# Attention bias added on DVE instead of PE, weight rounding moved ahead on ACT, and a new opening, in a two-layer streaming encoder

## The chip, the cores and the metric

The kernel is one program on 1 core of one Trainium2 chip. The metric is device time in microseconds (us); the figure quoted for a kernel is the median of several runs. Engines: PE (TensorE), DVE (VectorE), ACT (ScalarE), POOL (GpSimd), SP (SyncE, which here only issues DMAs). ACT issues DMAs too.

## What is computed

One step of a two-layer encoder over 1088 tokens (1024 prompt tokens and 64 sample tokens), model width 1024, all in float32. The change touches layer 0's attention and the first norm:

```
def _diff_attend(q, k, v, lam, qpos, kpos, table):
    ...
    s = jnp.einsum('bhqmd,bhkmd->mbhqk', q2, k2).astype(jnp.float32) * (DK_A ** -0.5)
    s = s + t5_bias(qpos, kpos, table)[None, None]
    mask = (kpos[None, :] // CHUNK) <= (qpos[:, None] // CHUNK)
    s = jnp.where(mask, s, NEG)
    p = jax.nn.softmax(s, axis=-1)
    a = p[0] - lam * p[1]
    return jnp.einsum('bhqk,bhkd->bhqd', a.astype(v.dtype), v)

def _trunk(x, p, past, w):
    ...
        h = rmsnorm(x, w['attn_norm'][i])
        ...
            y, k, v = diff_attn(h, w['w_qkv_a'][i], ...)
        ...
        x = x + y
        y, cs = conv_ffn(rmsnorm(x, w['ffn_norm'][i]), ...)
        x = x + y
        x = x + ple(x, p[i], w['ple_norm'][i], w['w_ple_gate'][i], w['w_ple_proj'][i])
```

There are 8 heads, and two softmax maps per head. The relative-position bias is constant far from the diagonal, so the kernel adds it only to the last 256 columns of keys of a tile (192 for the sample tokens); the constant part drops out of the softmax. The same 256 columns carry the chunk mask, as a large negative number.

## The kernel before, in words

Each engine has its own list of instructions, written out by hand, and the lists meet only at semaphores (`wait_ge`, `then_inc`). Every product is made to float32 accuracy out of three fp32r matmuls: high by high, high by low, low by high (`three`, lines 944 to 948). So each operand is first rounded (`_hi`) and then subtracted to get the rest (`_lo`).

**Opening.** ACT's DMA list loads the identity, four blocks of 128 tokens, six small constants, and then the other blocks as their buffers come free (`load_tokens`, four buffers `xtok`). PE transposes each block (line 1005) and DVE copies it into `x` (line 1908). Then PE turns the rows of gains and filters (line 1015) and makes the bias rows of 8 heads, a matmul of 32 rows by 384 columns each (line 1023). The first norm follows: ACT squares `x` in 8 rows of 1088 columns (`square`, line 1454), DVE adds them one after the other into `acc` (`add_squares`, line 1862), and PE averages over partitions (`norm`, line 992). ACT makes the inverse root (`root`, lines 1467 and 1469), and DVE and ACT make the normalised, rounded activations (`first_normalised`, lines 1941 and 1932, with `first_high`, line 1522). POOL meanwhile rounds and splits the first head's weights (lines 791 and 793).

**Attention of layer 0.** There are 72 tiles: 8 heads of 9 tiles `t`, the tile of 128 queries against 128(t+1) keys for t below 8, and the sample tile (t = 8) with 576 keys. PE's list for tile n (`attention_a`) is: turn the probabilities of tile n-2 (`probabilities_a`, line 1049), scores of tile n (`scores_a`, lines 1098 and 1106), half of a projection for the next keys, queries or values (`qkv_job`, lines 946 to 948), values of tile n-2 (`values_a`, line 1125), turns of stored tokens and of the output, and the other half of the projection. Scores of tile n wait until ACT has made both exponentials of tile n-1, because they use the same PSUM banks. The bias is added on PE: the identity times the bias, once for the bias's high part and once for its low part, for both maps (line 1106):

```
for part in (bias_hi, bias_lo):
    last = pe.matmul(psf[:, 1024 * m + b0:1024 * m + c1], ident_r[:, :], part[:, b0 + o:c1 + o],
```

DVE then takes the maxima (`maximum_a`, line 1961), ACT the exponentials (`exponentials_a`, line 1546), DVE combines the two maps (`difference`, lines 1971, 1973, 1976), and so on.

**Weights of the next head.** There is one buffer, `qkv_raw`, for the three pieces of weights (keys, queries, values). In tiles 4, 5 and 6 of a head, ACT rounds one piece (`qkv_weights_high`, line 1583), POOL subtracts (`split_qkv`, line 793), and only then SP may issue the load of the next piece (`qkv_chunk`, line 486). PE needs the queries' piece of the next head in tile 6, the keys' in tile 7, the values' in tile 8 (`AT_STEP`).

## Time and profile before

| | |
|---|---|
| median of 3 runs | 3297.39 us (3294.71 to 3301.14) |
| profiled execution, its own time | 3300.32 us |
| span in the profile | 3298.5 us |
| mean granted clock of TensorE | 0.975 of full |
| PE, DVE, ACT, POOL busy | 94%, 61%, 34%, 30% of the span |
| opening up to the first scores | 0 to 68.65 us |
| attention of layer 0, up to its projection | 68.65 to 647.8 us |

How to read it: times in rows are us from the start of the span. The page gives whole-span shares; the timeline gives the instructions in order, with what ended the idle time before them in brackets; a row of windows gives the busy time of each engine in one stretch. "L1106" is line 1106 of the kernel. A mean in a group with several shapes mixes them, so durations are taken from groups of one shape.

### The profile page before, as it was taken

What the parts mean: (1) busy time and instruction counts of PE and PEld (TensorE: products, weight loads), DVE (VectorE), ACT (ScalarE), POOL (GpSimd) and SP (SyncE); (2) the same over time, 40 slices, a digit from 0 to 9 for tenths busy, and PEclk for the clock granted to TensorE, in tenths of its full rate; (3) what the DMA queues carried; (4) which work ended last, traced back from release to release, by engine and by line L of the source; (5) the groups of instructions that cost most, each with busy time, mean ns of one, the idle gap of its engine ahead of it and who ended that gap; (6) DMA issues with size and microseconds to landing.
All of it is one profiled execution on the core that took longest, in us unless ns stands there. A gap on an engine that the chain in (4) does not pass through costs nothing.

```text
span 3298.5 us, 50415 instructions
## 1 busy us (share of the span) xinstructions
PE 3113.0 (94%) x19213; PEld 2990.2 (91%) x19213; DVE 1996.6 (61%) x3103; ACT 1123.8 (34%) x2368; POOL 995.5 (30%) x601
## 2 busy tenths in 40 slices
PE   6999999898999999999987999999999999999997
PEld 5898999797999999999977888889899999999897
DVE  6555554426656566566776677762666666556765
ACT  3555554303222221222431566651422222222242
POOL 2222222231222222222333777753122222212231
PEclk7999999899999999999998999999999999999998
DMA  3122221411111111111103211131111111111111
GB/s 119 55 62 67 63 69 58 136 45 32 45 40 45 46 46 46 46 41 57 40 14 103 62 58 54 57 116 45 33 46 46 45 46 45 39 46 45 53 39 60
DMA packets 254797, 182.21 MB, mean 55 GB/s; under 512 B 26916, under 2 KB 237556, under 8 KB 254452
## 3 DMA queue, kind: packets, MB, share of 16 engines
q1 hardware_dynamic: 239576, 163.53, 16.4%
q10 hardware_dynamic: 15004, 15.54, 1.4%
q8 instruction: 166, 2.72, 0.3%
q14 instruction: 51, 0.42, 0.0%
HBM read 142.54 MB, written 36.50 MB: 54 GB/s over the span
## 4 chain that ended last, share of the span: by engine, by line
PE 78%; DVE 9%; issue 5%; ACT 4%; DMA 2%; POOL 2%; SPq 0%; DVEq 0%; ACTq 0%; POOLq 0%
PE ps L946 22%; PE ps L948 22%; PE ps L947 22%; PE ps L1237 2%; PE ps L1125 2%; PE ps L1098 2%; PE ps L1032 2%; PE ps L1049 1%; PE ps L1106 1%; DVE t L2038 1%; POOL t L793 1%; DVE t L1862 1%; DMA t<-in_w_qkv_a 1%; DVE t L1891 1%; ACT t L1609 1%
## 5 line engine op out<-in xcount | busy, mean ns | idle before, releaser
L946 PE MATMUL ps<-t,t 128*128 128x384 f32 (+1 forms) x4920 | 1648.3, 335 | 64.7 <-POOL t L793 10.9
L948 PE MATMUL ps<-t,t 128*128 128x384 f32 (+1 forms) x4920 | 1617.4, 329 | 0.0
L947 PE MATMUL ps<-t,t 128*128 128x384 f32 (+1 forms) x4920 | 1616.9, 329 | 0.0
L946 PEld LDWEIGHTS ps<-t,t 128*128 128x128 f32 x4920 | 932.9, 190 | 103.8 <-DVE t L1878 27.9
L947 PEld LDWEIGHTS ps<-t,t 128*128 128x128 f32 x4920 | 933.8, 190 | 0.3 <-issue 0.2
L948 PEld LDWEIGHTS ps<-t,t 128*128 128x128 f32 x4920 | 932.7, 190 | 0.0
L762 POOL TENSOR_TENSOR t<-t,t 128x1024 fp32r<-128x1024 f32 x181 | 473.9, 2619 | 1264.6 <-ACT t L1661 1261.2
L1852 DVE TENSOR_TENSOR t<-t,ps 128x384 f32<-128x384 f32 x528 | 260.1, 523 | 146.3 <-PE ps L948 144.3
L2131 DVE TENSOR_SCALAR t<-t 128x2 f32 (+1 forms) x88 | 16.8, 191 | 438.7 <-ACT t L1687 438.7
L1661 ACT ACTIVATE t<-t 128x1024 fp32r<-128x1024 f32 x130 | 138.0, 1061 | 413.8 <-PE ps L948 413.8
L1675 ACT ACTIVATE t<-ps 128x384 f32<-128x384 f32 x176 | 86.6, 493 | 502.7 <-PE ps L948 502.7
L899 POOL TENSOR_TENSOR t<-t,t 128x128 f32<-128x128 f32 (+5 forms) x144 | 162.4, 1149 | 102.4 <-DVE t L2330 100.8
L756 POOL TENSOR_TENSOR t<-t,t 128x1024 fp32r<-128x1024 f32 x51 | 105.1, 2060 | 277.3 <-PE ps L948 276.8
L2140 DVE SCALAR_TENSOR_TENSOR t<-t,t,t 128x1090 f32<-128x1090 f32 x88 | 165.5, 1880 | 9.0 <-DVE t L2137 0.3
L2137 DVE TENSOR_SCALAR t<-t,t 128x1090 f32<-128x1090 f32 x88 | 161.8, 1838 | 1.7
L1961 DVE TENSOR_REDUCE t<-ps 128x1 f32<-128x128 f32 (+5 forms) x144 | 102.6, 753 | 91.8 <-PE ps L1106 91.7
L2038 DVE TENSOR_TENSOR t<-ps,t 128x512 fp32r<-128x512 f32 (+1 forms) x184 | 115.6, 632 | 68.7 <-ACT t L1609 66.1
L1546 ACT ACTIVATE t<-ps,t 128x128 f32<-128x128 f32 (+5 forms) x144 | 105.7, 739 | 90.7 <-DVE t L1961 90.7
L1454 ACT ACTIVATE t<-t 128x1088 f32<-128x1088 f32 x56 | 62.3, 1112 | 217.9 <-DVE t L2099 162.3
L1032 PE MATMUL ps<-t,t 128*128 128x128 f32 x700 | 110.2, 276 | 26.0 <-DVE t L2250 22.0
L1609 ACT ACTIVATE t<-ps 128x512 fp32r<-128x512 f32 (+1 forms) x184 | 101.3, 551 | 94.1 <-PE ps L1032 90.8
L1237 PE MATMUL ps<-t,t 128*128 128x256 f32 (+1 forms) x656 | 118.8, 298 | 13.8 <-DVE t L2064 6.3
(162 smaller groups left out, 3429.8 us busy)
## 6 DMA issues: line engine op xcount, KB each, us to landing
t<-in_w_ffn_in SPq DMA_DIRECT2D x88, 512.0 KB, 3.8
t<-in_w_ffn_out SPq DMA_DIRECT2D x44, 512.0 KB, 3.3
t<-in_w_qkv_a SPq DMA_DIRECT2D x24, 512.0 KB, 3.8
t<-in_w_ple_gate SPq DMA_DIRECT2D x16, 512.0 KB, 3.8
out<-t SPq DMA_DIRECT2D x32, 192.0 KB, 2.1
t<-in_x_prompt ACTq DMA_DIRECT2D x8, 512.0 KB, 7.3
t<-in_w_o_a SPq DMA_DIRECT2D x8, 512.0 KB, 4.2
t<-in_w_q_b SPq DMA_DIRECT2D x8, 512.0 KB, 4.4
```

Source lines behind the costliest of these rows:

```text
L762: pool.tensor_tensor(w_lo[slot][:, :], w_raw[slot][:, :], w_hi[slot][:, :].bitcast(F32), ALU.subtract).then_inc(w_split, 1)
L899: pool.tensor_tensor(probs, probs, rz[:, c + m:c + m + 1].broadcast_to([P, w]), ALU.mult).then_inc(scaled, 1)
L946: pe.matmul(out, a_hi, b_hi, start=start, stop=False, skip_group_check=True)
L947: pe.matmul(out, a_hi, b_lo, start=False, stop=False, skip_group_check=True)
L948: return pe.matmul(out, a_lo, b_hi, start=False, stop=stop, skip_group_check=True)
L1032: m = pe.transpose(ps[:, bank, 128 * b:128 * b + rows], src, ident[0:rows, 0:rows])
L1237: mm = pe.matmul(ps[:, 6, 0:256], v_both[r:P, vi, :], part[r:P, k % 2, 256 * b:256 * b + 256], start=g == 0 and b == 0 and part is bT_hi, ...
L1661: act.activation(w_hi[slot], w_raw[slot], ACT.Copy).then_inc(w_high_act, 1)
L1852: dve.tensor_tensor(xs, xs, ps[:, 8 - banks + j % banks, 0:w], ALU.add).then_inc(add_done, 1)
L2038: dve.tensor_tensor(bT_lo[:, k % 2, 0:w], ps[:, 4 + k % 2, 0:w], bT_hi[:, k % 2, 0:w].bitcast(F32), ALU.subtract).then_inc(t_free, 1)
L2137: dve.tensor_scalar(dst, ub[:, 2:T + 4], col(88), col(132), ALU.mult, ALU.add).then_inc(conv_step, 1)
L2140: dve.scalar_tensor_tensor(dst, ub[:, 1:T + 3], col(44), dst, ALU.mult, ALU.add).then_inc(conv_step, 1)
```

## The change

1. The bias is no longer a pair of matmuls. DVE adds it to the scores in PSUM (`biased`), both maps, ahead of the maxima. POOL's rounding and subtraction of the bias go away, and only its masking stays (`mask_bias`); the bias gets two buffers, used in turn, and SP's load of one waits for the mask of the head before and for the maxima of the head before that.
2. In ACT's list, the rounding of a weight piece stands ahead of the tile's exponentials instead of at the tile's end. The first head's pieces are rounded by ACT instead of POOL, and each has a buffer of its own.
3. The opening: the constants are loaded first, then all tokens, into nine buffers. PE makes the bias rows first. Then, block by block, PE turns the tokens, DVE copies them, ACT squares them, POOL adds the two halves of the squares, and PE sums over partitions and over the rest (`first_sums`). The rows of gains are turned last. `norm(0)` and its eight squares and seven additions are gone.

```diff
@@ sync
+                raw, loaded = (qkv_raw, qkv_loaded) if h else (first_raw[kind], qkv_first[kind])
+                if h:
+                    sp.wait_ge(qkv_split, 3 * h + kind)
...
                 if h:
-                    sp.wait_ge(bias_split, h)
-                sp.dma_start(bias_raw, skewed(rel_dram, h)).then_inc(bias_loaded, 16)
+                    sp.wait_ge(bias_masked, h)
+                if h >= 2:
+                    sp.wait_ge(max_done, 18 * (h - 1))
+                sp.dma_start(bias[h % 2], skewed(rel_dram, h)).then_inc(bias_loaded, 16)
@@ gpsimd
-                if h:
-                    pool.wait_ge(qkv_high, j - 2)
-                else:
-                    pool.wait_ge(qkv_loaded, 16 * (j + 1))
-                    pool.tensor_tensor(qkv_hi[kind], qkv_raw, zero.broadcast_to([P, CHUNK]), ALU.add).then_inc(qkv_round, 1)
-                    pool.wait_ge(qkv_round, j + 1)
-                pool.tensor_tensor(qkv_lo[kind], qkv_raw, qkv_hi[kind].bitcast(F32), ALU.subtract).then_inc(qkv_split, 1)
+                raw = qkv_raw if h else first_raw[kind]
+                pool.wait_ge(qkv_high, j + 1)
+                pool.tensor_tensor(qkv_lo[kind], raw, qkv_hi[kind].bitcast(F32), ALU.subtract).then_inc(qkv_split, 1)
...
-            def split_bias(h):
+            def mask_bias(h):
                 pool.wait_ge(bias_loaded, 16 * (h + 1))
-                pool.memset(bias_raw[0:64, 192:256], NEG).then_inc(bias_masked, 1)
-                pool.wait_ge(bias_masked, h + 1)
-                if h:
-                    pool.wait_ge(s_done, 18 * h)
-                pool.tensor_tensor(bias_hi, bias_raw, zero.broadcast_to([P, 256]), ALU.add).then_inc(bias_round, 1)
-                pool.wait_ge(bias_round, h + 1)
-                pool.tensor_tensor(bias_lo, bias_raw, bias_hi.bitcast(F32), ALU.subtract).then_inc(bias_split, 1)
+                pool.memset(bias[h % 2][0:64, 192:256], NEG).then_inc(bias_masked, 1)
...
+            for b in range(9):
+                n = P if b < 8 else TS
+                pool.wait_ge(first_squared, 2 * b + 2)
+                if b >= 2:
+                    pool.wait_ge(first_summed, b - 1)
+                pool.tensor_tensor(sq_half[b % 2][:, :, 0:n], sq_block[b % 2][:, 0, :, 0:n], sq_block[b % 2][:, 1, :, 0:n],
+                                   ALU.add).then_inc(first_added, 1)
@@ tensor
+            def first_sums(b):
+                n, s, a = P if b < 8 else TS, b // 3, 128 * (b % 3)
+                if b == 0:
+                    pe.wait_ge(setup_g, 5)
+                    pe.wait_ge(rel_copied, 8)
+                pe.wait_ge(first_added, b + 1)
+                for k in range(4):
+                    m = pe.matmul(ps[:, 4 + s, a:a + n], mean_w[:, :], sq_half[b % 2][:, k, 0:n], start=k == 0, stop=k == 3)
+                m.then_inc(first_summed, 1)
...
-                            pe.matmul(psf[:, 1024 * m + c0:1024 * m + c1], q[rows, a:b], k[rows, kc:kc + c1 - c0],
-                                      start=term == 0, stop=False, skip_group_check=True)
-                first, o = max(0, width - (256 if t < 8 else 192)), 256 - width
-                for m in range(2):
-                    for c0, c1, _, _, _ in pieces:
-                        b0 = max(c0, first)
-                        if b0 < c1:
-                            for part in (bias_hi, bias_lo):
-                                last = pe.matmul(psf[:, 1024 * m + b0:1024 * m + c1], ident_r[:, :], part[:, b0 + o:c1 + o],
-                                                 start=False, stop=part is bias_lo, skip_group_check=True)
-                    last.then_inc(s_done, 1)
+                            mm = pe.matmul(psf[:, 1024 * m + c0:1024 * m + c1], q[rows, a:b], k[rows, kc:kc + c1 - c0],
+                                           start=term == 0, stop=term == 2, skip_group_check=True)
+                            if c1 == width and term == 2:
+                                mm.then_inc(s_done, 1)
@@ scalar
-            for b in range(4, 9):
-                act.wait_ge(x_turned, 2 * (b - 3))
+            for b in (0, 1, 2, 4, 6, 8):
                 load_tokens(b)
...
+            for g in range(18):
+                b, half = divmod(g, 2)
+                n = P if b < 8 else TS
+                act.wait_ge(x_kept, g + 1)
+                if b >= 2:
+                    act.wait_ge(first_added, b - 1)
+                act.activation(sq_block[b % 2][:, half, :, 0:n], x[:, 4 * half:4 * half + 4, 128 * b:128 * b + n],
+                               ACT.Square).then_inc(first_squared, 1)
...
+            for kind in range(3):
+                qkv_weights_high(kind, 0)
...
             for n in range(TILES_A + 3):
                 if 2 <= n < TILES_A + 2:
                     probabilities_kept(n - 2)
+                if n < 9 * (HA - 1) and 4 <= n % 9 <= 6:
+                    qkv_weights_high(n % 9 - 4, n // 9 + 1)
                 if n < TILES_A:
                     exponentials_a(n, 0)
                     exponentials_a(n, 1)
...
-                if n < 9 * (HA - 1) and 4 <= n % 9 <= 6:
-                    qkv_weights_high(n % 9 - 4, n // 9 + 1)
@@ vector
+            def biased(n, m):
+                h, t = divmod(n, 9)
+                width = 128 * (t + 1) if t < 8 else PAST + TS
+                w = min(width, 256 if t < 8 else 192)
+                if t == 0 and m == 0:
+                    dve.wait_ge(bias_masked, h + 1)
+                dve.wait_ge(s_done, 2 * n + m + 1)
+                last = psf[:, 1024 * m + width - w:1024 * m + width]
+                dve.tensor_tensor(last, last, bias[h % 2][:, 256 - w:256], ALU.add).then_inc(bias_added, 1)
...
                 if n < TILES_A:
+                    biased(n, 0)
+                    biased(n, 1)
                     maximum_a(n, 0)
                     maximum_a(n, 1)
```

The order of ACT's list changes around tile 5 of every head but the last. Before, in the first head, from the end of tile 4 to the exponentials of tile 6 (L1583 rounds a piece of weights, L1538 keeps turned probabilities, L1546 are the exponentials):

```order
L1572 ACTIVATE t_94<-ps 128x320
L1583 ACTIVATE t_120<-t_112 128x1024
L1538 ACTIVATE t_104<-ps 128x512
L1546 ACTIVATE t_113,t_66<-ps,t_66 128x768 x2
L1589 ACTIVATE t_98<-ps 128x512
...
L1576 ACTIVATE t_106<-ps 128x320
L1583 ACTIVATE t_121<-t_112 128x1024
L1538 ACTIVATE t_104<-ps 128x512
L1538 ACTIVATE t_104<-ps 128x128
L1546 ACTIVATE t_114,t_66<-ps,t_66 128x896 x2
```

After the change, the same stretch (L1541 rounds weights, t_134 is the queries' piece and t_135 the values', L1571 keeps probabilities, L1579 are the exponentials):

```order
L1605 ACTIVATE t_102<-ps 128x320
L1571 ACTIVATE t_112<-ps 128x512
L1541 ACTIVATE t_134<-t_119 128x1024
L1579 ACTIVATE t_126,t_66<-ps,t_66 128x768 x2
L1615 ACTIVATE t_106<-ps 128x512
...
L1609 ACTIVATE t_114<-ps 128x320
L1571 ACTIVATE t_112<-ps 128x512
L1571 ACTIVATE t_112<-ps 128x128
L1541 ACTIVATE t_135<-t_119 128x1024
L1579 ACTIVATE t_127,t_66<-ps,t_66 128x896 x2
```

Each rounding has moved up by most of a tile: the queries' piece (the second) was rounded behind the exponentials of tile 5, and now stands between the kept probabilities and those exponentials.

PE's opening, after the change, from the start to the second block of sums (L1016 makes the bias rows, L1027 turns tokens, L1008 sums squares):

```order
L1016 MATMUL ps<-t_72,t_71 128x384 x8
L1027 MATMUL ps<-t_58,t_78 128x128 x8
L1027 MATMUL ps<-t_58,t_79 128x128 x8
L1008 MATMUL ps<-t_124,t_60 128x128 x4
L1027 MATMUL ps<-t_58,t_80 128x128 x8
L1008 MATMUL ps<-t_125,t_60 128x128 x4
```

Before, nine groups of turns stood first, then the rows and the bias rows, and the three matmuls of the norm at the end. Now the bias rows come first, and the sums of block b stand behind the turns of block b+1.

## Rows read from the trace of the kernel before

**Rows 1.** Window of one whole head: span, busy (instructions) of PE, PEld, DVE, ACT, POOL, clock, DMA.
```profile
212.19:283.08 70.89, 69.41 (x499) 64.79 (x498) 37.14 (x82) 36.80 (x103) 16.69 (x15) 1.00 0.21 64
```

**Rows 2.** Timeline of PE, tiles 4 to 7 of the third head: start, duration.
```profile
241.31 1.11 PE L1106 MATMUL ps<-t,t 128*128 128x128 f32 x8
242.25 0.36 PE L946 MATMUL ps<-t,t 128*128 128x320 f32 x1
...
247.46 1.32 PE L1098 MATMUL ps<-t,t 64*128 64x512 f32 x12
248.70 0.74 PE L1106 MATMUL ps<-t,t 128*128 128x256 f32 x4
249.28 0.31 PE L946 MATMUL ps<-t,t 128*128 128x320 f32 x1
...
254.87 1.49 PE L1098 MATMUL ps<-t,t 64*128 64x512 f32 x12
256.29 0.74 PE L1106 MATMUL ps<-t,t 128*128 128x256 f32 x4
258.51 0.45 PE L946 MATMUL ps<-t,t 128*128 128x384 f32 x1 [1.48 <-POOL t L793]
...
265.11 1.20 PE L1098 MATMUL ps<-t,t 64*128 64x512 f32 x8
```

**Rows 3.** Timeline of DVE around tile 5 of that head.
```profile
246.02 0.55 DVE L2015 COPY t<-ps 128x384 f32<-128x384 f32 x1
...
249.24 1.82 DVE L1961 TENSOR_REDUCE t<-ps 128x1 f32<-128x768 f32 x2 [0.90 <-PE ps L1106]
```

**Rows 4.** Timeline of ACT around tile 5 of that head.
```profile
247.46 1.05 ACT L1583 ACTIVATE t<-t 128x1024 fp32r<-128x1024 f32 x1
...
250.23 0.91 ACT L1546 ACTIVATE t<-ps,t 128x768 f32<-128x768 f32 x1 [1.23 <-DVE t L1961]
```

**Rows 5.** Chain of waits in that head: start, us, what.
```profile
251.02 3.92 DMA t<-in_w_qkv_a
...
256.11 2.36 POOL t L793
```

**Rows 6.** DVE groups that read PSUM, by shape: busy us, mean ns.
```profile
L2008 DVE TENSOR_TENSOR t<-ps,t 128x512 fp32r<-128x512 f32 x8 | 5.5, 691 | 6.2 <-ACT t L1589 6.2
...
L2022 DVE SCALAR_TENSOR_TENSOR t<-ps,t 128x320 fp32r<-128x320 f32 x8 | 3.9, 492 | 6.2 <-ACT t L1572 6.2
```

**Rows 7.** Timeline of PE, the last head's tile 6, with the wait before it.
```profile
619.87 1.51 PE L1049 MATMUL ps<-t,t 128*128 128x128 f32 x6 [4.75 <-DVE t L2015]
```

**Rows 8.** Timeline of PE in the opening.
```profile
25.20 10.57 PE L1023 MATMUL ps<-t,t 32*128 32x384 f32 x16 [1.43 <-DVE t L1919]
...
44.47 3.92 PE L992 MATMUL ps<-t,t 128*128 128x384 f32 x6 [8.69 <-DVE t L1862]
```

**Rows 9.** Timeline of DVE in the opening.
```profile
18.99 0.69 DVE L1908 COPY t<-ps 128x512 f32<-128x512 f32 x1 [0.16 <-PE ps L1005]
...
28.37 15.95 DVE L1862 TENSOR_TENSOR t<-t,t 128x1088 f32<-128x1088 f32 x7 [2.80 <-ACT t L1454]
...
47.29 1.15 DVE L1941 SCALAR_TENSOR_TENSOR t<-t,t,t 128x384 f32<-128x384 f32 x2 [2.97 <-ACT t L1469]
```

**Rows 10.** Timeline of ACT in the opening.
```profile
6.46 0.45 ACTq L1497 DMA_DIRECT2D t<-in_b_f  x1
...
41.73 1.28 ACT L1465 ACT_TABLE_LOAD   x1
```

**Rows 11.** POOL group of 512 columns, by shape: busy us, mean ns.
```profile
L899 POOL TENSOR_TENSOR t<-t,t 128x512 f32<-128x512 f32 x16 | 16.3, 1042 | 7.5 <-DVE t L2330 6.9
```

**Rows 12.** Windows of the opening.
```profile
22.00:24.00 2.00, 1.25 (x13) 0.84 (x11) 2.00 (x6) 0.69 (x1) 1.44 (x1) 1.00 0.00 0
...
26.00:28.00 2.00, 2.00 (x5) 1.08 (x4) 0.00 (x0) 1.15 (x2) 0.69 (x1) 0.50 0.29 83
```

**Rows 13.** Loads of weight pieces in the attention, issue to landing.
```profile
DMA to landing us min/median/max: 3.7/3.8/5.3
```

More of the change, by code:

```diff
@@ L270, in program @@
         xtok = [place(S0 + 9216 + 1024 * s, [P, D]) for s in range(4)]
+        xtok += [place(H0 + KT * T + 1024 * s, [P, D]) for s in range(5)]
+        token_pairs = [place(S0 + 9216 + 2048, [P, 2, D])] + [place(H0 + KT * T + 2048 * s, [P, 2, D]) for s in range(2)]
         N0 = S0 + 14944
@@ L292, in program @@
         kc_raw = place(S0 + 8832, [P, 4, P])
-        bias_raw = place(S0 + 9344, [P, 256])
-        bias_hi = place(S0 + 9600, [P, 256], F32R)
-        bias_lo = place(S0 + 9856, [P, 256], F32R)
+        bias = [place(S0 + 9344 + 256 * s, [P, 256]) for s in range(2)]
         ktok = place(S0 + 12160, [P, 9, P])
         qkv_raw = place(S0 + 13312, [P, CHUNK])
+        first_raw = [qkv_raw, place(S0 + 5904, [P, CHUNK]), place(S0 + 6928, [P, CHUNK])]
+        sq_block = [place(N0 + 1024 * s, [P, 2, 4, P]) for s in range(2)]
+        sq_half = [place(N0 + 2048 + 512 * s, [P, 4, P]) for s in range(2)]
         p_a = [place(S0 + 10112, [P, 2, 1024]), place(N0, [P, 2, 1024])]
@@ L989, in norm @@
             def norm(n):
-                pe.wait_ge(acc_done, 7 * (n + 1))
+                pe.wait_ge(acc_done, 7 * n)
                 for s, (a, w) in enumerate(SEGS):
                     pe.matmul(ps[:, s, 0:w], mean_w[:, :], acc[:, a:a + w], start=True, stop=True).then_inc(mean_done, 1)
+            def first_sums(b):
[7 more added lines that the diff above has]
+                m.then_inc(first_summed, 1)
+            pe.wait_ge(consts_loaded, 96)
+            pe.wait_ge(rel_widened, 1)
+            for h in range(8):
+                if h >= 4:
+                    pe.wait_ge(rel_copied, h - 3)
+                pe.matmul(ps[:, 4 + h % 4, 0:RELW], rel_wide[:, h, :], onehot[:, :], start=True, stop=True).then_inc(rel_made, 1)
             pe.wait_ge(ident_loaded, 16)
@@ L1268, in queries_b @@
                         mm.then_inc(gemm_done if s < 2 else chunk_done, 1)
-            norm(0)
             attention_a()
@@ L1465, in root @@
                     act.preload_act_table_set("natural_log_exp_and_others")
-                act.wait_ge(mean_done, 3 * n + s + 1)
-                act.activation(rstd[:, a:a + w], ps[:, s, 0:w], ACT.Ln, bias=eps_mean).then_inc(ln_done, 1)
+                if n:
+                    act.wait_ge(mean_done, 3 * (n - 1) + s + 1)
+                else:
+                    act.wait_ge(first_summed, 3 * s + 3)
+                act.activation(rstd[:, a:a + w], ps[:, s if n else 4 + s, 0:w], ACT.Ln, bias=eps_mean).then_inc(ln_done, 1)
                 act.wait_ge(ln_done, 3 * n + s + 1)
@@ L1484, in load_tokens @@
             def load_tokens(b):
[L1486 to L1487 removed]
+                if b < 2:
+                    act.dma_start(xtok[b], x_prompt[0, 128 * b:128 * b + 128, :]).then_inc(tok_loaded[b], 16)
+                elif b < 8:
+                    act.dma_start(token_pairs[b // 2 - 1], x_prompt[0, 128 * b:128 * b + 256, :].rearrange("(a p) d -> p a d", p=P)
+                                  ).then_inc(tok_loaded[1 + b // 2], 16)
+                else:
+                    act.dma_start(xtok[8][0:TS, :], x_sample[0]).then_inc(tok_loaded[5], 16)
             act.dma_start(ident, c_ident).then_inc(ident_loaded, 16)
[L1490 to L1491 removed]
             act.dma_start(causal_in, c_causal).then_inc(consts_loaded, 16)
@@ L1524, in _ @@
             first_high(range(14))
+            act.wait_ge(setup_v, 2)
+            act.activation(lexp, lsum, ACT.Exp).then_inc(setup_a, 1)
             def probabilities_kept(n):
```

99 lines of the change are left out of this document (44 added, 55 removed).

## The prediction

> **What bounds the kernel now.** Three views carry the argument. I read the windows first, to see which engine is full in which stage; then the timelines of PE, DVE and ACT in one head, to see what each waits for; then the opening. In one whole head of layer 0's attention PE is busy for 69.4 of 70.9 us at full clock, while DVE is busy for 37 us and ACT for 37 [rows 1]. So PE sets the pace, and what leaves PE's list there is worth its whole time, as long as the chain DVE, ACT, back to PE keeps up. The one wait in such a head is on POOL: in tile 6 PE stands for 1.48 us until the queries' weights of the next head are split [rows 2]. In the opening PE is mostly idle: it ends its bias rows at 35.8 us and starts the norm's sums at 44.47 [rows 8], behind the seven additions on DVE [rows 9].
>
> I sum against the profiled execution, 3300.3 us (1.8 us over its span). The median of the runs shown is 2.9 us lower, and I forecast in its terms. About 0.2% (7 us) is what a measurement here can tell from no change.
>
> **Bias matmuls out of PE.** In an ordinary tile the four matmuls take from 248.70 to 249.28, 0.58 us; in a tile whose 256 columns cross a bank there are eight, from 241.31 to 242.25, 0.94 us [rows 2]. A head has seven of the first kind (the first tile is a little cheaper) and two of the second: 5.9 us a head. Nothing takes their place on PE.
>
> **Bias additions on DVE.** Two a tile, 128x256 from PSUM and back. No row has this form. The nearest are 691 ns for 512 columns and 492 ns for 320 [rows 6]; the line through them gives 0.42 us for 256, and a lower bound is half of the 512 row, 0.35; the upper is all of it, 0.69, if writing PSUM costs extra. I take 0.42, of which some 0.35 counts when additions follow each other: 0.7 us a tile. DVE has the room (37 + 6 of 65 us), so the question is only whether the exponentials come too late. In tile 5 the maxima start at 249.24, 0.54 us after the scores' last matmul group gave way to the bias at 248.70, and take 1.82; the exponentials take 0.91 each [rows 3, 4]. They end at 252.1, and PE asks for them at 254.87 [rows 2]: 2.8 us to spare. The additions use up 0.3 of this, PE's shorter tile another 0.6. In tiles 6 and 7 the maxima and exponentials are longer, and there the spare time all but goes; I charge 0.4 us a head for it.
>
> **Weight rounding ahead of the exponentials.** Before, ACT rounded the keys' piece at 247.46; POOL took 2.4 us, the load of the queries' piece 3.92 from 251.02, and POOL's second split, from 256.11, is what PE waits for in tile 6 [rows 4, 5]. Rounding the keys' piece a tile earlier frees the buffer earlier, so PE no longer waits: this gives back the 1.48 us and 0.16 of start-up (258.51 less 256.29, less 0.58), 1.6 us a head. But SP's list has the two stores of the keys between: they need the copy of 246.02, end 0.57 later [rows 3], and only then can the load go. I follow it from the scores of tile 5, called 0. That copy now ends at +0.2 (before at -0.9; PE's tile 4 is 0.94 shorter, DVE's additions add 0.2). Two stores to issue, 1.0: the load starts at +1.2 and lands at +5.1. ACT now waits for it **in front of** the exponentials: rounding to +6.2, exponentials to +8.0, read-out to +8.2. PE wants to start the scores of tile 6 at 7.41 - 0.58 = +6.8 [rows 2]. So it waits 1.35 us there. The values' piece does the same to tile 6: split done at +8.7, landed at +12.6, rounded at +13.7, exponentials to +15.9; PE asks at +16.2 (tile 6 without bias and wait takes 10.24 - 2.22 = 8.0 us [rows 2]). That one is just in time.
>
> A middle head so comes to -5.9 - 1.6 + 1.35 + 0.4 = **-5.7 us**, six of them -34. In the first head the tiles 0 to 3 are led by DVE, which still makes the normalised activations; the additions cost there what PE saves, and the rest gives -2.5. In the last head six tiles give -3.7, but in its last three PE already waits for DVE, 4.75 us in tile 6 alone [rows 7]; additions of 0.7 plus a later start in place of 0.3 of matmuls cost 0.5 each: -2. Attention: **-39 us**.
>
> **The opening.** Before, the first normalised row starts at 47.29 [rows 9]. Now the constants come first: the last was issued by 6.9, behind four token loads [rows 10]; without these I estimate 5.0, landed at 7, spread by DVE at 7.8. If they take the 3.7 us of a weight piece [rows 13], it is 9.5. The bias rows take 10.6 us, as before [rows 8], and hold up the tokens, which are there already: first turns at 18.4. A block then has turns and sums. At half clock four turns go with a copy of 0.69 us and a wait of 0.16 [rows 9], so eight take 1.7 us; the norm's sums took 3.92 for 1088 columns [rows 8], so 512 columns take 1.7 to 1.8. PE: 3.4 us a block. At full clock this is 1.7, but then copies (two of 0.69), a square, POOL's addition (1.04 for this width [rows 11], 1.3 allowed, as it reads two operands) and the sums form a loop of 5.0 us for two blocks: 2.5 a block. The first two blocks fill the loop (6.4 us), then one more, so block 3 starts at 28.2 and block 8 at 40.7 (full) to 45.2 (half); I take 43. After it come the last squares (2 us), three weight roundings on ACT (1.05 each [rows 4]), which stand in front of the root, a table load of 1.28 [rows 10] and the root, 1.2: first normalised row at 50.7, **3 us later**. The additions on DVE (16 us) are gone, but PE's bias rows and turns have moved in front of everything. The gains' rows (ready by 48.6) and POOL's splits (until 54) stay hidden, since the matmuls wait for the third root anyway, and that moves along. The table of bias rows is stored 20 us earlier; no one waits for it.
>
> The clock could turn this. Before, the bias rows (16 matmul records, of 32 rows) kept PE busy for 10.57 us, and the granted clock in them was 0.50, that is 1.2 GHz [rows 8, 12]; the sum goes by this. The other case is the third rival. Beside it stands a rule of the Trainium skill (TensorE: Matmul & The Clock Gate, "Part 1: The HAM clock gate"): the half rate is the default and the engine's activity releases it. By that rule most of the bias rows and all turns and sums would run at full clock, and the total would be some 3255 us; this trace's rows did not follow it there.
>
> **Sum.** -39 + 3 = -36 us: 3264 against the profiled execution, **3261 us** in terms of the median.
>
> **Rivals.**
> 1. *The DVE and ACT chain binds.* If an addition costs 0.69 us [rows 6], each tile's chain is 0.7 us longer. In tiles 3 to 8 it then outlasts PE's work and the head gives back 2.5 to 3 us: 7 heads, 18 us, **3280**. For it: the spare 2.8 us of tile 5 is the most there is. Against: DVE is busy for half of a head [rows 1]. 0.2.
> 2. *The exponentials are not late.* If SP's load goes out earlier than I reckon, the 1.35 us fall away in seven heads: **3252**. Against: the copy of the keys precedes it in SP's list. 0.13.
> 3. *The opening gains*, because the clock rises during the bias rows: five of eight at half of their 1.3 us, 3.2 us, and the first three blocks at 2.5 instead of 3.4, 2.7. That is 6 us less, so the opening gains 3: **3255**. For it: after the turns at 22 to 24 us the clock was 1.00 [rows 12]. 0.1.
> 4. *Slower than before.* The mechanism is ACT's wait for the loads in front of the exponentials of tiles 5 and 6. Each us that a load takes over 3.92 costs 2 us a head, 14 in seven. From 6.5 us on, the whole 36 us are eaten; at 7.3 us the result is **3308**. Against: loads in this stage took 3.7 to 5.3 [rows 13]. 0.05.
> 5. *The change does not do what it says*: PE is not the bound but only looks busy, since matmul ends are modelled. Then taking 5.9 us a head from it gives nothing: **3297**. Against: PE's starts follow each other without gaps. 0.05.
>
> **Numbers.** The forecast has 0.47. Its own spread is the opening (-3 to +8, if the constants land late and the clock stays at half) and the waits of tiles 6 to 8 (0 to 1.5 us a head): 3252 to 3274. With the first three rivals the range is 3245 to 3283. Leaving out the slow case and the no-change case, faster by over 0.2% has 0.9, the same 0.05, slower 0.05.
>
> **What would show it.** In the profile after: no matmuls of the identity by the bias; additions on DVE, 144 of them, of 0.42 us; a head of 65.2 us; no wait for POOL's split in tile 6, but one of 1.3 us for ACT's exponentials at the scores of tile 6, and before them an idle ACT that waits for the load; bias rows from about 8 to 18 us at clock 0.50; first normalised row near 50.7. I am wrong if additions take 0.6 or more, if heads take over 68 us, or if the first scores come before 68 or after 76 us.

## The result and the profile after

| | before | after |
|---|---|---|
| median | 3294.74 us (12 runs, 3290.23 to 3301.14) | 3287.87 us (12 runs, 3284.56 to 3292.98) |
| ratio | | 0.998, 95% interval 0.9972 to 0.9988 |
| profiled execution: own time, span, clock | 3300.32, 3298.5 us, 0.975 | 3289.06, 3287.2 us, 0.978 |
| first scores | 68.65 us | 70.38 us |
| attention's projection begins | 647.79 us | 650.13 us |
| a middle head (the third) | 70.89 us | 70.87 us |
| the six middle heads | 70.7 to 70.9 us, one 73.2 | 69.7 to 71.8 us |

The forecast was 3261 us in a range from 3245 to 3283. The kernel is 7 us faster, at the edge of what can be told from no change, and the middle heads, from which 34 of the attention's 39 us were to come, did not move.

One head after the change, as a row of windows (the columns are those of [rows 1]):

```profile
218.28:289.15 70.87, 66.63 (x455) 60.61 (x454) 42.87 (x100) 36.34 (x103) 15.35 (x13) 0.98 0.21 64
```

PE's busy time fell from 69.41 us [rows 1] to 66.63, with 44 instructions fewer. But the head is as long as before: PE now stands still for 4.2 us. Timeline of PE in tiles 3 to 6 of that head; L1069 turns blocks in PSUM, L1116 makes scores, L951 is the first matmul of a projection:

```profile
244.82 0.52 PE L1069 MATMUL ps<-t,t 128*128 128x128 f32 x3 [0.33 <-DVE t L2050]
245.27 1.25 PE L1116 MATMUL ps<-t,t 64*128 64x512 f32 x12
...
251.92 0.63 PE L1069 MATMUL ps<-t,t 128*128 128x128 f32 x4 [0.57 <-DVE t L2050]
252.48 1.31 PE L1116 MATMUL ps<-t,t 64*128 64x512 f32 x12
...
260.87 0.76 PE L1069 MATMUL ps<-t,t 128*128 128x128 f32 x5 [1.94 <-DVE t L2043]
261.56 2.61 PE L1116 MATMUL ps<-t,t 64*128 64x512 f32 x12
264.09 0.69 PE L951 MATMUL ps<-t,t 128*128 128x384 f32 x1
```

The waits all stand at turns (L1069), in front of the scores, and none at the scores. A turn writes one of two PSUM banks, and needs DVE to have copied out what the turn before last left there (`bank_kept`). DVE around tiles 4 and 5 (L1988 adds the bias, L1996 takes maxima, L2011 is the difference of the maps, L2050 copies turned tokens, L2043 subtracts the cached keys):

```profile
246.56 0.76 DVE L1988 TENSOR_TENSOR ps<-ps,t 128x256 f32<-128x256 f32 x2 [0.88 <-PE ps L1116]
247.23 1.54 DVE L1996 TENSOR_REDUCE t<-ps 128x1 f32<-128x640 f32 x2
249.77 0.17 DVE L2006 RECIPROCAL t<-t 128x2 f32<-128x2 f32 x1 [1.00 <-ACT t L1579]
249.97 0.22 DVE L2008 SCALAR_TENSOR_TENSOR t<-t 128x1 f32<-128x1 f32 x1
250.22 0.88 DVE L2011 SCALAR_TENSOR_TENSOR t<-t,t 128x640 f32<-128x640 f32 x1
251.03 0.28 DVE L2019 COPY t<-ps 128x128 f32<-128x128 f32 x1
251.23 0.55 DVE L2050 COPY t<-ps 128x384 f32<-128x384 f32 x1
...
260.03 0.69 DVE L2043 TENSOR_TENSOR t<-ps,t 128x512 fp32r<-128x512 f32 x1 [3.07 <-ACT t L1615]
```

Read it downwards: the copy L2050 has nothing to do with the exponentials, but it stands behind the difference, which waits for them, and they wait for the maxima and so for the additions. ACT and SP in tile 5 (L1541 rounds weights, L1579 are the exponentials, L1615 rounds the cached keys; L520 and L521 store keys, L491 loads the queries' piece):

```profile
256.69 1.06 ACT L1541 ACTIVATE t<-t 128x1024 fp32r<-128x1024 f32 x1 [3.48 <-DMA t<-in_w_qkv_a]
257.65 0.88 ACT L1579 ACTIVATE t<-ps,t 128x768 f32<-128x768 f32 x1
...
259.40 0.59 ACT L1615 ACTIVATE t<-ps 128x512 fp32r<-128x512 f32 x1
```

```profile
251.80 0.39 SPq L520 DMA_DIRECT2D out<-t  x1
252.24 0.48 SPq L521 DMA_DIRECT2D out<-t  x1
252.76 0.59 SPq L491 DMA_DIRECT2D t<-in_w_qkv_a  x1
```

The late copy (ends 251.78) holds the stores and so the load, which lands 3.9 us after its issue. ACT waits 3.48 us for it. Between the exponentials and what PE asks for stand the cached keys' rounding and DVE's subtraction, 1.3 us more. The windows of the stretch (the granted clock is the third number from the end) show a second loss:

```profile
251.90:260.80 8.90, 7.01 (x53) 6.33 (x53) 4.43 (x10) 5.33 (x14) 2.37 (x1) 1.00 0.37 107
260.80:264.80 4.00, 3.93 (x19) 3.05 (x20) 2.35 (x7) 1.93 (x5) 0.00 (x0) 0.58 0.46 131
```

Right behind the wait of 1.94 us the granted clock was 0.58 of full over 4 us, nearly the lower level of 1.2 GHz. The scores of tile 6 took 2.61 us, against 1.49 before [rows 2]. Four of the six middle heads have such a stretch; the two that have none, with waits of 2.17 and 1.98 us, are the shortest (69.9 and 69.7 us).

The opening, PE (L1016 makes the bias rows, L1027 turns tokens, at 40.19 those of block 8), DVE (L1965 normalises), and POOL's three splits (L797):

```profile
8.75 10.57 PE L1016 MATMUL ps<-t,t 32*128 32x384 f32 x16 [8.75 <-DVE t L1931]
19.26 3.54 PE L1027 MATMUL ps<-t,t 128*128 128x128 f32 x16
...
25.15 1.04 PE L1027 MATMUL ps<-t,t 128*128 128x128 f32 x8
...
40.19 0.71 PE L1027 MATMUL ps<-t,t 64*128 64x64 f32 x8
...
51.36 0.66 PE L951 MATMUL ps<-t,t 128*128 128x384 f32 x1 [6.29 <-DVE t L1956]
```

```profile
47.21 3.47 DVE L1965 SCALAR_TENSOR_TENSOR t<-t,t,t 128x384 f32<-128x384 f32 x2 [1.85 <-ACT t L1481]
...
51.07 0.61 DVE L1965 SCALAR_TENSOR_TENSOR t<-t,t,t 128x384 f32<-128x384 f32 x1
```

```profile
42.91 7.35 POOL L797 TENSOR_TENSOR t<-t,t 128x1024 fp32r<-128x1024 f32 x3 [0.22 <-ACT t L1541]
```

The first normalised row starts at 47.21, as early as before [rows 9]. But the first two rows take 3.47 us, against 1.15 [rows 9], while POOL's splits run until 50.26. PE's first projection starts at 51.36, against 49.11 before. The kernels below bear the delay out: in five profiles with the old opening it starts at 48.5 to 49.3 us, in eight with the new one at 50.1 to 51.8. The first scores scatter more, 64.9 to 68.7 us with the old opening and 68.0 to 71.0 with the new.

### The profile page after: what moved, and what is told of

Its sections match the earlier page's. It is cut to its first block, busy times and chain, and to the rows that moved or that the text cites. A ratio compares the mean times of both kernels' runs of the same rounds, so it can differ in the third digit from the quotient of the medians.

```text
span 3287.2 us, 49995 instructions
## 1 busy us (share of the span) xinstructions
PE 3080.2 (94%) x18927; PEld 2950.0 (90%) x18927; DVE 2014.2 (61%) x3240; ACT 1125.2 (34%) x2381; POOL 994.3 (30%) x591
## 4 chain that ended last, share of the span: by engine, by line
PE 74%; DVE 11%; issue 6%; ACT 5%; DMA 2%; POOL 1%; SPq 0%; ACTq 0%; DVEq 0%; POOLq 0%
PE ps L951 22%; PE ps L953 21%; PE ps L952 21%; ACT t L1579 2%; PE ps L1248 2%; PE ps L1116 2%; PE ps L1052 1%; PE ps L1069 1%; PE ps L1136 1%; DMA t<-in_w_qkv_a 1%; DVE t L2073 1%; DVE t L1996 1%; DVE t L1917 1%; ACT t L1635 1%; DVE t L1904 1%
## 5 line engine op out<-in xcount | busy, mean ns | idle before, releaser
L951 PE MATMUL ps<-t,t 128*128 128x384 f32 (+1 forms) x4920 | 1651.1, 336 | 60.8 <-DVE t L1956 11.5
L951 PEld LDWEIGHTS ps<-t,t 128*128 128x128 f32 x4920 | 931.9, 189 | 110.0 <-DVE t L1904 31.4
L1579 ACT ACTIVATE t<-ps,t 128x128 f32<-128x128 f32 (+5 forms) x144 | 105.3, 736 | 87.3 <-DVE t L1996 87.3
L1069 PE MATMUL ps<-t,t 128*128 128x128 f32 x576 | 92.3, 281 | 43.3 <-DVE t L2050 18.3
L1052 PE MATMUL ps<-t,t 128*128 128x128 f32 x700 | 110.2, 276 | 23.8 <-DVE t L2287 19.8
L1463 ACT ACTIVATE t<-t 128x1088 f32<-128x1088 f32 x48 | 53.4, 1112 | 211.0 <-DVE t L2136 162.3
```

Source lines behind the costliest of these rows:

```text
L951: pe.matmul(out, a_hi, b_hi, start=start, stop=False, skip_group_check=True)
L1052: m = pe.transpose(ps[:, bank, 128 * b:128 * b + rows], src, ident[0:rows, 0:rows])
L1579: act.activation(p_a[n % 2][:, m, 0:w], psf[:, 1024 * m:1024 * m + w], ACT.Exp, bias=negmax[:, col:col + 1], accum_out=zsum[:, col:col + 1 ...
```

## The experiments

All ratios are to the kernel before on the same chip.

**One part at a time.** bias_only puts the change's `biased`, `mask_bias` and short `scores_a` into the kernel before; opening_only is the changed kernel without bias and ACT edits. The other two move two lines of ACT's list:

```diff
@@ round_only
                     probabilities_kept(n - 2)
+                if n < 9 * (HA - 1) and 4 <= n % 9 <= 6:
+                    qkv_weights_high(n % 9 - 4, n // 9 + 1)
                 if n < TILES_A:
                     exponentials_a(n, 0)
...
-                if n < 9 * (HA - 1) and 4 <= n % 9 <= 6:
-                    qkv_weights_high(n % 9 - 4, n // 9 + 1)
@@ after_round_back: the same two hunks, reversed
```

> The kernel before with the bias added on DVE, and nothing else of the change. Theory A (ACT's weight rounding, now in front of the exponentials and waiting there for a load, eats the gain): the additions alone are good. A tile gives back 0.48 us (0.58 of matmuls less 0.1 of start-up of the next group), less waits of 0.3 to 0.6 us for DVE's copies of turned tokens in tiles 2, 3, 4 and 7; no wait over 0.7 us in tile 5. About 3.5 us a head less, 8 heads: ratio 0.992, some 3269 us. Rival B (the additions make DVE's list too late by themselves): PE's turns wait in tile 5 too, a middle head stays at 70 us or more, ratio 0.998 or above.

> The kernel before with only ACT's rounding of the next head's weights moved ahead of the exponentials. Theory A: PE waits 1.5 to 2.8 us for DVE's subtraction of the cached keys at the end of tile 5, the granted clock falls to half behind it for some 3 us (1.5 us more), and the wait for POOL in tile 6 (1.6) goes: +2 us a head, seven heads, ratio 1.004, some 3309 us. Rival (the prediction's own sum for this part: -1.6 + 1.35): no change, ratio 1.000. Rival B: the rounding is harmless, -1.6 a head, ratio 0.9966.

> The kernel before with only the new opening (the first head's weights rounded by ACT with it). First scores at 70.4 us as in the changed kernel, 1.7 later than before. Theory C (the first head is late because DVE, which still makes normalised activations, has the additions on top): the first head stays at 72.9 us, total +1.7, ratio 1.0005. Rival D (the first head is late because of the opening itself): first head 76 us or more, total +5, ratio 1.0015. If the 13 us that the two profiles differ after the attention are more than chance, they must show here: ratio 0.997 or less.

> The changed kernel with ACT's rounding back at the tile's end (bias on DVE and new opening stay). Theory A: about 3.5 us in seven heads come back against the changed kernel less 1.6 for POOL's wait in tile 6, tile 5 without a wait over 0.7 us: ratio 0.993, some 3273 us. Rival B: PE still waits for DVE's copies in tile 5 and after it, ratio 0.997 to 0.999.

| | median | ratio (95%) | middle head |
|---|---|---|---|
| bias_only | 3286.05 | 0.998 (0.997 to 0.9989) | 69.2 to 71.0 |
| round_only | 3293.93 | 1.0007 (0.9998 to 1.0015) | 71.1 to 71.6 |
| opening_only | 3292.43 | 0.9999 (0.999 to 1.0008) | 70.7 to 70.8 |
| after_round_back | 3283.25 | 0.9972 (0.9962 to 0.9982) | 69.0 to 71.0 |

Theory A fell: with the bias alone there is no wait in tile 5, and yet of the 23 us that it promised only 6 came. PE in tile 6 of the fourth head of bias_only (L940 is the first matmul of the projection):

```profile
323.83 1.49 PE L1090 MATMUL ps<-t,t 64*128 64x512 f32 x12
...
328.16 0.44 PE L940 MATMUL ps<-t,t 128*128 128x384 f32 x1 [2.84 <-POOL t L793]
```

The wait for POOL has grown from 1.48 us [rows 2] to 2.84: the chain of rounding, split, load, rounding, split does not get shorter when PE does. Taking 2.1 us of bias matmuls from tiles 4 to 6 mostly made PE wait. In some heads the clock is low behind this wait as well: after_round_back, at the same place of the same head, after a wait of 3.02 us:

```profile
333.00:337.50 4.50, 4.36 (x18) 4.36 (x19) 1.54 (x3) 1.04 (x3) 0.09 (x1) 0.62 0.40 117
```

round_only costs 0.4 to 0.8 us in five of the middle heads: POOL's wait is gone, and waits of 1.26 us for the cached keys and 0.50 for the next copy have come (fourth head). Theory A had 2 us for it. The whole kernel shows no loss that could be measured.

The first head, 72.86 us before and 77.97 after, takes 72.50 us in opening_only and 75.99 in bias_only. So it is late by the additions, as theory C has it, and not by the opening; leaving the additions out (round_back_no_add below) takes it from 76.63 us in after_round_back to 72.37.

**Where the rest went.** Four kernels from the changed one:

```diff
@@ after_sp_order (sync)
-                store_keys_a(h, 2)
                 if h < HA - 1:
                     qkv_chunk(1, h + 1)
+                store_keys_a(h, 2)
+                if h < HA - 1:
                     load_cached_keys(h + 1)
@@ after_sp_diff: this and (vector)
                     maximum_a(n, 1)
-                    if n % 9 != 5:
-                        difference(n)
...
                     output_turned(n - 3)
-                if n < TILES_A and n % 9 == 5:
+                if n < TILES_A:
                     difference(n)
@@ after_no_loads (sync)
                 if h:
-                    sp.wait_ge(qkv_split, 3 * h + kind)
+                    return
@@ and (scalar)
                 if h:
-                    act.wait_ge(qkv_loaded, 16 * (j - 1))
@@ round_back_no_add (vector), with the rounding back
-                dve.wait_ge(bias_added, 2 * n + m + 1)
+                dve.wait_ge(s_done, 2 * n + m + 1)
...
-                    biased(n, 0)
-                    biased(n, 1)
```

Two of them do not compute the encoder: after_no_loads leaves out the loads of the weight pieces for heads 1 to 7, round_back_no_add the bias and the chunk mask. They only price what they leave out.

> The changed kernel, with SP's load of the queries' piece issued before its stores of the last keys and not behind them. Theory A2 (in tile 5 ACT waits in front of the exponentials for a load that stands behind stores in SP's list, and PE waits for what follows): the load goes out some 3 us earlier, at about 249.8 in the third head and not at 252.8; the wait of 1.9 to 2.8 us for the cached keys' copy goes, tile 5 takes 7.0 us, the granted clock stays full behind it, and in tile 6 no engine waits for POOL: 3 us a head, seven heads, ratio to before 0.992, some 3267 us. Rival B (DVE's list is too late by itself): tile 5 stays above 8 us, ratio above 0.996.

> As after_sp_order, and in DVE's list the difference of the two maps stands behind the copies of turned tokens in every tile and not in tile 5 alone. Theory B2 (the waits of 0.3 to 0.6 us in tiles 2, 3, 4 and 7 come from copies that stand behind the difference, which waits for the exponentials): these waits go in tiles 3, 4 and 7, 1.1 us a head, 9 us in all below after_sp_order. Rival: the copies wait for PE's turns by then, and output_kept now holds up the difference and so the turns of probabilities: no gain.

> The changed kernel, where the loads of weight pieces for heads 1 to 7 are left out, so that these heads are computed with the first head's pieces. It measures what the loads in the chain cost. Theory A2: ACT never waits in front of the exponentials, tile 5 takes 7.0 us and tile 6 at most 9 us, a middle head 67 us, ratio to before 0.991 or less. Rival B: the waits for DVE's copies stay, a middle head 69 us or more, ratio above 0.995.

> The kernel after_round_back (bias on DVE, new opening, rounding at the tile's end), with the additions left out: no bias and no chunk mask are applied. It measures the price of the 144 additions. Theory B2 (each addition delays the copies behind it, and PE waits for them): the waits of 0.3 to 0.6 us in tiles 2, 3, 4 and 7 go, about 1.3 us a head less, but POOL's split keeps the wait in tile 6 at 3 us or more, so a middle head 68 to 69.5 us, ratio to before 0.994. Rival (the additions cost nothing, they lie beside PE's work): the same waits, ratio 0.997 as with the additions.

| | median | ratio (95%) | middle head |
|---|---|---|---|
| after_sp_order | 3268.61 | 0.9918 (0.9905 to 0.9932) | 67.4 to 69.3 |
| after_sp_diff | 3234.00 | 0.9816 (0.9802 to 0.9829) | 64.5 |
| after_no_loads | 3263.52 | 0.9907 (0.9892 to 0.9922) | 67.2 |
| round_back_no_add | 3272.33 | 0.9938 (0.9925 to 0.9952) | 68.8 to 70.4 |

SP's order alone gives 19 us, as expected: the load goes out ahead of the stores (SP of after_sp_order, third head), and tile 5 takes 6.93 us.

```profile
244.06 0.38 SPq L491 DMA_DIRECT2D t<-in_w_qkv_a  x1
246.08 0.39 SPq L520 DMA_DIRECT2D out<-t  x1
246.51 0.48 SPq L521 DMA_DIRECT2D out<-t  x1
```

Without loads at all it is only 5 us better, and the intervals overlap, so that cause is used up. DVE's order was worth much more than I had put on it: 35 us on top, not 9. The head of after_sp_diff has no gap left:

```profile
203.19:267.64 64.45, 64.11 (x455) 59.56 (x454) 44.52 (x101) 36.59 (x103) 16.11 (x13) 1.00 0.24 71
```

The third head of each, tile by tile, in us from scores to scores:

| tile | 0 | 1 | 2 | 3 | 4 | 5 | 6 | 7 | 8 |
|---|---|---|---|---|---|---|---|---|---|
| before | 8.09 | 7.40 | 6.16 | 6.30 | 7.32 | 7.41 | 10.24 | 8.69 | 9.28 |
| after | 7.66 | 6.93 | 6.07 | 6.33 | 7.21 | 9.08 | 10.47 | 8.69 | 8.43 |
| after_sp_order | 7.66 | 6.93 | 6.07 | 6.34 | 7.20 | 6.93 | 10.13 | 8.69 | 8.44 |
| after_diff_late | 7.66 | 6.93 | 6.10 | 5.80 | 6.43 | 8.28 | 8.02 | 8.21 | 8.39 |
| after_sp_diff | 7.67 | 6.92 | 6.08 | 5.80 | 6.43 | 7.03 | 7.99 | 8.22 | 8.39 |

In round_back_no_add tiles 3, 4 and 7 take 5.80, 6.55 and 8.21 us: leaving the additions out helps there as much as moving the copies ahead. So it is the additions that made the copies late, by B2's mechanism. The wait of 0.34 us in tile 2 has another cause (DVE's queries, L2057), and tile 2 is as long in all the changed kernels.

**Both orders, crossed, and the opening.**

```diff
@@ before_diff_late and after_diff_late: the vector hunks above, alone
@@ sp_diff_old_opening: after_sp_diff without the opening's hunks
@@ sp_diff_lag2_rounds (tensor), with a third sq_half and POOL's wait one block later
-                if b:
-                    first_sums(b - 1)
+                if b >= 2:
+                    first_sums(b - 2)
+            first_sums(7)
             first_sums(8)
@@ sp_diff_lag2_rounds (scalar), in the loop of the squares
+                if g in (7, 11, 15):
+                    qkv_weights_high((g - 7) // 4, 0)
```

> The kernel before, with only DVE's list changed: the difference of the two maps stands behind the copies of turned tokens in every tile. Theory B2 (before the change these copies were just in time, and only the additions made them late): PE waited for none of them, so nothing is won but some 2 us in the last head, ratio 0.999 to 1.000. Rival (the order of DVE's list cost as much before as after): 8 us a head less would show as a ratio of 0.99.

> The changed kernel with DVE's copies ahead of the difference in every tile; SP's list is as in the changed kernel, so the load of the queries' piece is late. Theory A2 with B2 (two separate causes that add up): tiles 3, 4, 6, 7 take what they take in after_sp_diff (5.8, 6.4, 8.0, 8.2 us), tile 5 keeps its wait of 1.9 us or more for the cached keys' copy: a middle head 67 to 68 us, ratio 0.990 to 0.992. Rival (one cause: with DVE's copies early the store of the keys and the load go out early too): tile 5 without a wait over 0.7 us, a head below 65.5 us, ratio below 0.985.

> As after_sp_diff, but with the opening of the kernel before: bias on DVE, rounding ahead, SP's load ahead of the stores, DVE's copies ahead of the difference. It tells what the new opening is worth in the best kernel so far. If the opening costs 2.3 us up to the first projection and no more, as in the profiles: some 2 us faster than after_sp_diff, ratio 0.981. If the late start also costs the first head: 4 us or more, ratio 0.980.

> As after_sp_diff, with a faster opening: PE sums a block's squares behind the turns of the second block after it (three buffers for the halves), and ACT rounds the first head's weights between its squares, not behind them. Theory (the loop of turn, copy, square, addition and sum sets 2.5 us a block, and three roundings stand in front of the root): a block takes 1.8 us, the last sums end near 37 and not at 43.8, PE's first projection starts near 46 and not at 51.4: 5 us less than after_sp_diff, 3229 us, ratio 0.980. Rival (the first projection is held by POOL's splits or DVE): less than 2 us.

| | median | ratio (95%) |
|---|---|---|
| before_diff_late | 3281.54 | 0.9964 (0.9953 to 0.9976) |
| after_diff_late | 3242.90 | 0.9849 (0.9833 to 0.9865) |
| sp_diff_old_opening | 3240.27 | 0.9833 (0.9818 to 0.9848) |
| sp_diff_lag2_rounds | 3227.56 | 0.9800 (0.9786 to 0.9814) |

The crossing settles it. Copies ahead of the difference give the changed kernel 45 us and the kernel before 13. In the kernel before its middle heads stay at 70.8 to 71.3 us (one 72.7); it gains in the first head (71.2 for 72.9) and above all in the last (68.7 us from its first scores to the projection, for 79.1), where the waits of 4.75 and 3.70 us become 1.36 and 0.79. My 2 us were too few because I took the last head's waits for the end of the exponentials. The changed kernel's last head gains 9 us in the same way. In the profiles of the first seven heads together the same edit is worth 34 us after the change and 1 before it. With the copies ahead, most middle heads take 65.7 to 65.8 us, against the 65.2 forecast, and the wait in tile 5 is 1.0 to 1.8 us there (third head):

```profile
244.98 0.74 PE L1069 MATMUL ps<-t,t 128*128 128x128 f32 x5 [1.13 <-DVE t L2043]
```

Neither expectation held: the two causes do not simply add up, since an early copy also lets the store and the load go out early; SP's order is then worth 9 us and not 19. The best kernel, sp_diff_lag2_rounds, is 60 us (1.8%) faster than the changed one, where 3229 us had been expected. Its first projection starts at 44.72 us, 6.6 earlier, but its first head is 2.7 us longer than that of after_sp_diff, and the intervals of the two overlap. The new opening itself is worth nothing that could be measured in opening_only. sp_diff_old_opening, expected 2 us faster than after_sp_diff, is 6 us slower, with intervals that overlap; up to the projection the two profiles are level (592.5 and 593.0 us), so what difference there is lies behind it.

**Where the measured 7 us are.** Up to the projection the changed kernel's profile is 2.3 us behind, so they lie in stages whose code is the same. The profile has a queue of instruction loads. Before and then after, whole span (packets, MB, share):

```profile
q8 instruction: 166, 2.72, 0.3%
```

```profile
q8 instruction: 128, 2.10, 0.3%
```

From 660 us, behind the projection, to 3230 us it is 132 against 97; the table below counts the same stretch. Four kernels shift the code of the kernel before by what the new opening adds:

```diff
@@ before_pe33 (tensor), ahead of norm(0)
+            pe.wait_ge(x_kept, 18)
+            for i in range(33):
+                pe.matmul(ps[:, 3, i:i + 1], mean_w[:, :], ident[:, i:i + 1], start=True, stop=True)
@@ before_act10 (scalar), ahead of the activation of lexp
+            for i in range(10):
+                act.activation(spare[:, i:i + 1], ident[:, i:i + 1], ACT.Copy)
@@ before_sp1 (sync)
+            sp.dma_start(spare[:, 63:64], subln_a[0].rearrange("(p a) -> p a", a=1)).then_inc(spare_loaded, 16)
@@ before_all4: all three, and six memsets of a column on POOL
```

> The kernel before, with 33 matmuls of one column more on PE in its idle time ahead of the first norm's sums (as many as the new opening adds). Theory E (how far the code stands shifted against its 16 KB loads decides how many of these fall into the later stages, and these cost time there): if PE's code is the one, the loads behind the projection fall from 132 to some 96 and these stages take 2638 us and not 2646: ratio 0.9976. Rival F (another engine's code, or something else in the new opening): 132 loads, 2646 us, ratio 1.000. Either way the time of these stages goes with the number of loads.

> The kernel before, with one small DMA more in SP's list in the opening. Theory E for SP's code: some 96 loads of instructions behind the projection and 2638 us there, ratio 0.9976. Otherwise 132 loads, 2646 us, ratio 1.000.

> The kernel before, with ten activations of one column more on ACT in the opening, while ACT waits for the first norm. Theory E for ACT's code: some 96 loads of instructions behind the projection and 2638 us there, ratio 0.9976. Otherwise 132 loads, 2646 us, ratio 1.000.

> The kernel before, with all of these additions, and six memsets of one column on POOL. Theory E: some 96 loads of instructions behind the projection and 2638 us there, ratio 0.9976. If it has 132 loads as well, the shift of the code on these four engines does not explain it, and it stays open.

| kernels, one profile each | loads there (q8) | projection to end, us |
|---|---|---|
| the five old openings | 130 to 132 | 2642.1 to 2650.7, mean 2646.4 |
| before_sp1, before_act10 | 132, 133 | 2645.4, 2647.8 |
| before_pe33 | 114 | 2647.6 |
| before_all4, opening_only, after_round_back | 105 | 2644.4, 2644.2, 2640.7 |
| the other seven new openings | 94 to 97 | 2634.7 to 2640.1, mean 2637.3 |

The ratios were 1.0001 (0.9993 to 1.001), 0.9992 (0.9983 to 1.0), 0.9997 (0.9988 to 1.0007) and 0.9996 (0.9986 to 1.0006), in the order of the expectations. So 33 small matmuls on PE do change how many loads fall behind the attention (132 to 114, and 105 with the rest), but none of these additions brought a gain that could be measured. The profiles with 94 to 97 loads took 9 us less there on average than those with 130 to 133 (2637.3 and 2646.4 us), but before_pe33, with 114, took as long as the latter. That the loads cause it is not shown: no kernel changed their number to 96 and nothing else.

## Why the prediction was wrong

- **Bias matmuls out of PE, -5.9 a head.** The matmuls are gone, but tile 1 got only 0.47 us shorter and not 0.58: the projection's first matmul, now right behind the scores, takes 0.45 us where it took 0.34 behind the bias. That is about 1 us a head which I had not charged.
- **Additions on DVE.** 144 there are, 112 of them of 256 columns at 426 ns: the estimate of 0.42 was right, and rival 1 with its 0.69 was wrong in its price.
- **The step that failed is "2.8 us to spare".** I measured DVE's spare time at PE's next need for the exponentials. PE's next need for DVE was earlier in its list, the turn into a bank that DVE must have copied out, and there the spare time was 0.3 us. The kernel before shows it in two rows, which I did not read for this: DVE's subtraction of the cached keys ends at 253.89 and PE's turn starts at 254.23.

```profile
253.20 0.69 DVE L2008 TENSOR_TENSOR t<-ps,t 128x512 fp32r<-128x512 f32 x1 [0.78 <-ACT t L1589]
```

```profile
246.93 0.60 PE L1049 MATMUL ps<-t,t 128*128 128x128 f32 x4
...
254.23 0.71 PE L1049 MATMUL ps<-t,t 128*128 128x128 f32 x5
```

  The copy in tile 4 ends at 246.57 [rows 3], and PE's turn came at 246.93. My own working put this copy at +0.2 after the scores of tile 5, though the turn that needs its bank stands 0.5 us ahead of those scores; I used the figure for the store alone. Instead of 0.4 us a head the late copies cost the difference between after and after_diff_late: 4 to 5 us in the middle heads, 7 in the first.
- **Weight rounding ahead.** The load went out at +0.3 after the scores of tile 5, a us earlier than reckoned, and landed at +4.2. The wait was 1.9 to 2.8 us and not 1.35, and stood one step earlier on PE, because cached keys' rounding and subtraction lie between exponentials and turn. The clock behind it cost 1.5 us more in tile 6 (third head: 10.47 less 0.80 of waiting, against 10.13 less 1.95 in after_sp_order), in four of the six middle heads, a term the sum did not have. In round_only, without the additions, the move costs 0.4 to 0.8 us in most middle heads, where -0.25 was forecast.
- **First head**, forecast -2.5: it took 77.97 us against 72.86, +5.1, with 3.06 us of waiting for DVE's normalised rows and 3.40 for the cached keys. **Last head**, forecast -2: 79.06 to 77.30 us from its first scores to the projection, -1.8. Late copies cost some 10 us there in both kernels (79.06 to 68.71 us in before_diff_late, 77.30 to 68.00 in after_diff_late), so they hardly enter the difference.
- **The opening**, forecast +3: first projection +2.25, first scores +1.73. The end fits, its parts do not, so the fit is partly luck. Block 8 came at 40.19 and not at 43, since the blocks went at full clock (2.5 us each), and the first normalised row did not move. The delay came from DVE's slow first rows beside POOL's splits, 3.47 us for two. The Trainium skill (SBUF — State Buffer, "Who interferes with whom") says where the two engines meet: they share one pair of ports, under an exclusive lock, and a DVE instruction with two SBUF inputs contends for it with a POOL instruction that reads SBUF. The trace agrees: the pair of rows ends at 50.68, right behind the last split at 50.26, and behind that a row takes 0.61 us.

  The bias rows took 10.57 us, as forecast, at the pace of the lower clock. Here the view misleads: the row of windows prints 1.00 for them, but this profile has no record of the clock before 22.52 us, and the view prints 1.00 also from 0 to 8 us, where PE does nothing.

```profile
0.00:8.00 8.00, 0.00 (x0) 0.00 (x0) 0.07 (x1) 0.05 (x1) 0.56 (x9) 1.00 0.57 132
10.00:18.00 8.00, 8.00 (x14) 4.14 (x13) 0.00 (x0) 2.94 (x6) 0.00 (x0) 1.00 1.04 389
```

  before_pe33 has clock records at both levels within this group. Its rows for line 1023 alone (busy time of PE and PEld, then the clock) count seven matmuls in 2 us at full clock and four at half:

```profile
25.40:27.40 2.00, 2.00 (x7) 1.17 (x8) 1.00 0.04 8
29.00:31.00 2.00, 2.00 (x4) 1.03 (x4) 0.50 0.68 199
```

  A matmul of the group takes 481 ns at full clock there and 842 at half. In the changed kernel none takes less than 842. The turns behind the bias rows also still ran slowly, 3.54 us for sixteen, against 1.04 for eight later. The Trainium skill (TensorE: Matmul & The Clock Gate, "Part 1: The HAM clock gate") has the half rate as the default that activity releases; the trace agrees with it only for the turns and sums, at full clock from 22.52 us on, and not for the bias rows, which kept PE busy for 10.57 us at half pace. So the condition of rival 3, a clock that rises during the bias rows, did not come about; its other half, early blocks at 2.5 us, did.
- **The rivals.** Rival 1 had the result's mechanism (the chain over DVE and ACT binds) but 18 us as its price, since it counted PE's waits at the scores too. It had 0.2; the time of 3288 lay outside the range. Rival 5, PE not the bound, is refuted by after_sp_diff: with the orders mended a middle head is 6.4 us shorter than before, and the one wait on POOL in it was only 1.5.

## What to carry to other kernels

When work leaves the engine that bounds, look up each thing that it waits for, in the order of its own list, and take the smallest spare time and not the one at the big operation; banks that are handed back count as such. An instruction put into a full chain delays all that stands behind it in the same list, so move what others wait for ahead of what only waits itself; the same edit was worth 13 us before the change and 45 after it. A wait in front of a critical step should never be for a transfer that stands behind unrelated stores in its queue.

## What the hardware showed that I had not expected

- The bias rows' matmuls (32 rows by 384 columns) took 481 ns at full clock and 842 at half (before_pe33). There and in five more kernels with the old opening the clock fell in the middle of this group, though PE was busy without a gap. Ahead of the first clock record a view prints 1.00, and only the durations tell the clock.
- In the changed kernel waits of 1.94, 1.97, 2.08 and 2.79 us in tile 5 were followed by a stretch at the lower clock (0.58 over 4 us behind the first), waits of 1.98 and 2.17 us were not, nor was one of 2.84 us in bias_only. So such a wait can cost 1.5 us more than its length, but not each time.
- Loads of instructions, 16 KB each, share the span with the kernel's own transfers, and 33 small matmuls more in the opening change how many there are in the 2.6 ms behind the attention (132 to 114).
